# Joint opening of two key tiles from quarter pieces, six unsplit gate halves, and output by two queues, in a streaming-encoder layer

## The edit

- The first four halves become K0 and K1 interleaved (both first halves, then both second halves). The first unit is loaded in four quarter pieces between the first x tiles, split piece by piece, and each x column is used for both tiles as it comes, in two banks of their own (`first_tiles`, `tile_bank`).
- All squares go to ScalarE (six buffers) and all their sums to VectorE; GpSimd has no part in the opening. The norm's product follows half 4 instead of half 2, and the own halves are spread differently among the tiles.
- Six halves of G are not split: `whole_columns` multiplies them in float32, two products for each half, straight from the ring.
- The four stores go out by two queues, SP and ScalarE's, in another order.

```diff
-POOL_SQ = list(range(0, KT, 2))
-ACT_SQ = list(range(1, KT, 2))
-SQ_AFTER = [5, 12]
+SQUARES = 6
+EARLY_SQ = {4: 0, 6: 1, 8: 2, 10: 3, 12: 4}
...
-for (_kind, _h), _follow in zip([(_kind, _h) for _kind in "KF" for _h in range(HEADS)],
-                                [(0, 0), (0, 4), (4, 0)] + [(2, 2), (3, 2), (2, 3)] * 2 + [(2, 2), (3, 2), (3, 0)] + [(0, 0)] * 4):
+OF += [("K", _h, _k) for _k in range(2) for _h in range(2)]
+for (_kind, _h), _follow in zip([(_kind, _h) for _kind in "KF" for _h in range(HEADS)][2:],
+                                [(0, 4), (4, 3)] + [(3, 2), (2, 3), (2, 2)] * 2 + [(3, 2), (4, 0)] + [(0, 0)] * 4):
     for _k in range(2):
         OF.append((_kind, _h, _k))
         OF += [_own.pop(0) for _ in range(_follow[_k])]
...
+WHOLE = {("G", 0, 5), ("G", 1, 5), ("G", 2, 3), ("G", 2, 6), ("G", 3, 4), ("G", 3, 5)}
+SPLIT_HALVES = [_n for _n in range(HALVES) if OF[_n] not in WHOLE]
+SPLITS = {_n: _i for _i, _n in enumerate(SPLIT_HALVES)}
...
+KEYS_AT = []
 for _h in range(HEADS):
     SC_AT.append(max([LAST["K", _h] + 2, AQ_T[_h // GH] + 1] + [x + 2 for x in SC_AT[-1:]]))
+    KEYS_AT.append(max([LAST["K", _h] + 1] + [x + 1 for x in SC_AT[_h - 2:_h - 1] if _h >= 2]))
...
-            if n < 4:
-                return first_in[n], 16
+            if 2 <= n < 4:
+                return first_in[n - 2], 16
...
+        def high_part(n):
+            return w_hi[SPLITS[n] % NHIGH][:]
...
+        def tile_bank(t):
+
+            return bank[4 + t if t < 2 else t % 2]
...
-            load_x(0)
-            load_half(0)
-            for i in range(1, 4):
-                load_x(i)
-            load_half(1)
+            def load_piece(i, part):
+                cols = slice(i * HW + part * HW // 2, i * HW + (part + 1) * HW // 2)
+                sp.dma_start(ring[0][:, cols], w_all[0][:, cols]).then_inc(piece_in[2 * part + i], 16)
+
+            for part in range(2):
+                load_x(part)
+                load_piece(0, part)
+                load_piece(1, part)
+            load_x(2)
+            load_x(3)
+            load_half(2)
+            load_half(3)
             for i in range(4, 8):
                 load_x(i)
-            load_half(2)
-            load_half(3)
...
-            for i in range(DC):
+            for i, done in ((2, res_dve), (0, res_act)):
                 cols = slice(S * i, S * i + S)
-                sp.wait_ge(*((res_act, i + 1) if i < 2 else (res_dve, i - 1)))
+                sp.wait_ge(done, 1)
                 sp.dma_start(outT[:, cols], h[0:OWN, cols]).then_inc(stored, 16)
...
-            nc.gpsimd.memset(sq_sum[0][:], 0.0).then_inc(sq_added[0], 1)
-            for i, m in enumerate(POOL_SQ):
-                pool.wait_ge(x_in[m // 2], 16)
-                pool.wait_ge(sq_added[0], i + 1)
-                nc.gpsimd.tensor_tensor(sq[0][:], xs[:, m, :], xs[:, m, :], ALU.mult).then_inc(sq_ready[0], 1)
-                pool.wait_ge(sq_ready[0], i + 1)
-                nc.gpsimd.tensor_tensor(sq_sum[0][:], sq_sum[0][:], sq[0][:], ALU.add).then_inc(sq_added[0], 1)
...
-                if n >= NHIGH:
-                    act.wait_ge(half_done, n - NHIGH + 1)
-                nc.scalar.activation(w_hi[n % NHIGH][:], raw(n), ACT.Copy).then_inc(hi_ready, 1)
+                if SPLITS[n] >= NHIGH:
+                    act.wait_ge(half_done, SPLIT_HALVES[SPLITS[n] - NHIGH] + 1)
+                nc.scalar.activation(high_part(n), raw(n), ACT.Copy).then_inc(hi_ready, 1)
...
+            def high_piece(i, part):
+                cols = slice(part * HW // 2, (part + 1) * HW // 2)
+                act.wait_ge(piece_in[2 * part + i], 16)
+                nc.scalar.activation(w_hi[i][:, cols], raw(i)[:, cols], ACT.Copy).then_inc((piece_hi, hi_ready)[part], 1)
...
             def square(m):
-                i = ACT_SQ.index(m)
-                if i >= 2:
-                    act.wait_ge(sq_added[1], i)
-                nc.scalar.activation(sq[1 + i % 2][:], xs[:, m, :], ACT.Square).then_inc(sq_ready[1], 1)
+                if m >= SQUARES:
+                    act.wait_ge(sq_added, max(1, m - SQUARES))
+                nc.scalar.activation(sq[m % SQUARES][:], xs[:, m, :], ACT.Square).then_inc(sq_ready, 1)
...
-                if m == 1:
-                    high(0)
-                if m == 9:
-                    high(1)
-                if m in SQ_AFTER:
-                    square(ACT_SQ[SQ_AFTER.index(m)])
-            high(2)
-            for m in ACT_SQ[len(SQ_AFTER):]:
+                if m == 0:
+                    high_piece(0, 0)
+                    high_piece(1, 0)
+                if m == 3:
+                    high_piece(0, 1)
+                    high_piece(1, 1)
+                if m == 7:
+                    high(2)
+                    high(3)
+                if m in EARLY_SQ:
+                    square(EARLY_SQ[m])
+            for m in range(len(EARLY_SQ), 8):
                 square(m)
-            high(3)
+            high(4)
+            for m in range(8, 12):
+                square(m)
+            high(5)
+            for m in range(12, KT):
+                square(m)
...
-            high(4)
-            high(5)
             high(6)
...
-                if 6 < n + AHEAD < HALVES and n > 1:
+                if 6 < n + AHEAD < HALVES and n > 1 and n + AHEAD in SPLITS:
                     high(n + AHEAD)
...
+            for i, done in ((1, res_act), (3, res_dve)):
+                cols = slice(S * i, S * i + S)
+                act.wait_ge(done, 2)
+                act.dma_start(outT[:, cols], h[0:OWN, cols]).then_inc(stored, 16)
...
-                dve.wait_ge(hi_ready, n + 1)
-                nc.vector.tensor_tensor(low_part(n), raw(n), w_hi[n % NHIGH][:].bitcast(F32),
+                dve.wait_ge(hi_ready, SPLITS[n] + 1)
+                nc.vector.tensor_tensor(low_part(n), raw(n), high_part(n).bitcast(F32),
                                         ALU.subtract).then_inc(lo_ready, 1)
...
+            def low_piece(i, part):
+                cols = slice(part * HW // 2, (part + 1) * HW // 2)
+                dve.wait_ge(*((piece_hi, i + 1) if part == 0 else (hi_ready, i + 1)))
+                nc.vector.tensor_tensor(low_part(i)[:, cols], raw(i)[:, cols], w_hi[i][:, cols].bitcast(F32),
+                                        ALU.subtract).then_inc((piece_lo, lo_ready)[part], 1)
...
-                nc.vector.tensor_tensor(dst[:], bank[t % 2][:], rstd[:], ALU.mult).then_inc(tile_read, 1)
...
-            nc.vector.memset(sq_sum[1][:], 0.0).then_inc(sq_added[1], 1)
-            def add_square(i):
-                dve.wait_ge(sq_ready[1], i + 1)
-                dve.wait_ge(sq_added[1], i + 1)
-                nc.vector.tensor_tensor(sq_sum[1][:], sq_sum[1][:], sq[1 + i % 2][:], ALU.add).then_inc(sq_added[1], 1)
+            def add_square(m):
+                dve.wait_ge(sq_ready, m + 1)
+                if m > 1:
+                    dve.wait_ge(sq_added, m - 1)
+                nc.vector.tensor_tensor(sq_sum[:], sq[0][:] if m == 1 else sq_sum[:], sq[m % SQUARES][:],
+                                        ALU.add).then_inc(sq_added, 1)
             for m in range(KT):
                 window_low(m)
-                if m == 1:
-                    low(0)
-                if m == 9:
-                    low(1)
-                if m in SQ_AFTER:
-                    add_square(SQ_AFTER.index(m))
-            low(2)
-            for i in range(len(SQ_AFTER), len(ACT_SQ)):
-                add_square(i)
-
-            dve.wait_ge(sq_added[0], len(POOL_SQ) + 1)
-            dve.wait_ge(sq_added[1], len(ACT_SQ) + 1)
-            nc.vector.tensor_tensor(sq_sum[1][:], sq_sum[1][:], sq_sum[0][:], ALU.add).then_inc(sq_added[1], 1)
-            low(3)
+                if m == 0:
+                    low_piece(0, 0)
+                    low_piece(1, 0)
+                if m == 3:
+                    low_piece(0, 1)
+                    low_piece(1, 1)
+                if m == 7:
+                    low(2)
+                    low(3)
+            for m in range(1, 8):
+                add_square(m)
             low(4)
+            for m in range(8, 12):
+                add_square(m)
             low(5)
+            for m in range(12, KT):
+                add_square(m)
             low(6)
...
-                    if n == LAST["K", hd] + 1:
+                    if n == KEYS_AT[hd]:
                         keys(hd)
...
-                if 6 < n + AHEAD < HALVES and n > 1 and n != LAST["D", DC - 1]:
+                if 6 < n + AHEAD < HALVES and n > 1 and n != LAST["D", DC - 1] and n + AHEAD in SPLITS:
                     low(n + AHEAD)
...
             def window_tile(n, kind, i, k):
                 t = i + (HEADS if kind == "F" else 0)
-                out = bank[t % 2][:]
-                if k == 0 and t >= 2:
+                out = tile_bank(t)[:]
+                if k == 0 and t >= 4:
                     pe.wait_ge(tile_read, t - 1)
```

(76 more changed lines are left out.)

## The computation

```python
a = rmsnorm(h, norm_mix)                       # h: (512, 2048), float32
hq, hf, hi, hg, aq, ak, av = split(a @ w_in)   # 7 parts of 1024 columns
y = concat([hgrn2_mixer(hq, hf, hi, hg, lb, hg_norm), chunk_attention(aq, ak, av, rel_bias)])
h = h + y @ w_out
h = h + conv_ffn(rmsnorm(h, norm_ffn), w_up, conv_w, conv_b, w_down)   # inner width 5632
gate = sigmoid(rmsnorm(h, norm_ple) @ w_ple_gate)
h = h + gate * (p @ w_ple_proj)
out = rmsnorm(h, final_norm)
```

## Baseline

| | before |
|---|---|
| time, median of 3 runs | 989.72 us (987.75 to 990.14) |
| the profiled execution: its own time / its span | 983.92 us / 982.1 us |
| spans of the eight cores | 972.1 to 982.1 us |
| PE, DVE, ACT, POOL busy | 93%, 70%, 58%, 13% |
| chain that ended last, by engine | PE 53%, DVE 29%, DMA 9%, ACT 6% |
| read from HBM by the core | 239.77 MB, mean 245 GB/s |

### One profiled run, no edit

The page is one execution under the profiler, slowest core; times in us unless marked ns, Lnnn a source line. Parts: engine busy times, 40 slices in busy tenths (PEclk is TensorE's granted clock), DMA queues, the critical chain, the costliest instruction groups (busy, mean ns, idle before and its releaser), DMA issues.

```text
span 982.1 us, 10868 instructions; the slowest of 8 cores (972.1 to 982.1 us)
## 1 busy us (share of the span) xinstructions
PE 917.2 (93%) x4106; PEld 630.0 (64%) x4106; DVE 689.1 (70%) x759; ACT 572.8 (58%) x743; POOL 125.1 (13%) x93
## 2 busy tenths in 40 slices
PE   3899999999999999999999999999999998998775
PEld 2666777777888888888865555555555554555343
DVE  7885565765663423232269989889999999999887
ACT  5363455556221113212267788888888887976786
POOL 6300000000000000000000033333333332000013
PEclk9899999999999999999999999999999999998999
DMA  9973454655221235254799999999999999999991
GB/s 262 290 246 132 168 211 175 214 190 196 87 85 44 86 124 177 86 171 170 249 292 342 345 338 340 339 343 332 341 337 345 334 343 336 338 341 339 330 340 57
DMA packets 35374, 241.00 MB, mean 245 GB/s; under 512 B 4470, under 2 KB 4854, under 8 KB 7158
## 3 DMA queue, kind: packets, MB, share of 16 engines
q1 hardware_dynamic: 33872, 237.52, 71.1%
q10 hardware_dynamic: 1450, 2.80, 1.2%
HBM read 239.77 MB, written 0.52 MB: 245 GB/s over the span
## 4 chain that ended last, share of the span: by engine, by line
PE 53%; DVE 29%; DMA 9%; ACT 6%; issue 3%; ACTq 1%; SPq 0%; DVEq 0%
DVE ring_lo L841 21%; DMA ring<-in_weights 7%; PE bank L1211 6%; PE bank L1213 6%; PE bank L1212 6%; PE bank L1192 5%; PE bank L1194 5%; PE bank L1193 5%; PE bank L1225 4%; PE bank L1227 4%; PE bank L1226 4%; ACT w_hi L549 3%; DVE spare_lo L841 3%; ACT tap L672 2%; DVE a_lo L846 2%
## 5 line engine op out<-in xcount | busy, mean ns | idle before, releaser
L841 DVE TENSOR_TENSOR ring_lo<-ring,w_hi 128x1024 fp32r<-128x1024 f32 x388 | 475.1, 1263 | 178.5 <-ACT w_hi L549 177.1
L549 ACT ACTIVATE w_hi<-ring 128x1024 fp32r<-128x1024 f32 x388 | 391.7, 1056 | 238.1 <-PE bank L1213 107.7
L1225 PE MATMUL bank<-w_hi,n_hi 128*66 128x512 f32 x352 | 139.0, 395 | 0.5 <-DVE n_lo L1041 0.5
L1226 PE MATMUL bank<-w_hi,n_lo 128*66 128x512 f32 x352 | 138.3, 393 | 0.0
L1192 PE MATMUL bank<-a_hi,w_hi 128*128 128x512 f32 x256 | 105.3, 411 | 18.8 <-DVE ring_lo L841 14.4
L516 POOL TENSOR_TENSOR tap<-tap,tap 128x256 f32<-128x256 f32 x22 | 36.3, 1651 | 669.9 <-DVE tap L1051 669.9
L1227 PE MATMUL bank<-ring_lo,n_hi 128*66 128x512 f32 x292 | 114.9, 394 | 0.0
L1193 PE MATMUL bank<-a_lo,w_hi 128*128 128x512 f32 x256 | 101.8, 398 | 0.0
L1194 PE MATMUL bank<-a_hi,ring_lo 128*128 128x512 f32 x256 | 101.7, 397 | 0.0
L1211 PE MATMUL bank<-w_hi,a_hi 128*128 128x512 f32 x256 | 101.4, 396 | 0.0
L1212 PE MATMUL bank<-w_hi,a_lo 128*128 128x512 f32 x256 | 99.6, 389 | 0.0
(11 more groups left out here) (207 smaller groups left out, 1168.6 us busy)
## 6 DMA issues: line engine op xcount, KB each, us to landing
ring<-in_weights SPq DMA_DIRECT2D x191, 1024.0 KB, 17.5
spare<-in_weights SPq DMA_DIRECT2D x28, 1024.0 KB, 15.9
xs<-in_x SPq DMA_DIRECT2D x8, 512.0 KB, 11.6
ring<-in_weights SPq DMA_DIRECT2D x6, 512.0 KB, 17.2
bias<-in_bias ACTq DMA_DIRECT2D x1, 1056.0 KB
h<-in_x_own ACTq DMA_DIRECT2D x1, 528.0 KB
gain_row<-in_gain_rows ACTq DMA_DIRECT2D x1, 512.0 KB, 9.5
out_t<-h SPq DMA_DIRECT2D x4, 128.0 KB, 2.4
```

The costliest lines, as they stand in the source:

```text
L549: nc.scalar.activation(w_hi[n % NHIGH][:], raw(n), ACT.Copy).then_inc(hi_ready, 1)
L841: nc.vector.tensor_tensor(low_part(n), raw(n), w_hi[n % NHIGH][:].bitcast(F32), ALU.subtract).then_inc(lo_ready, 1)
L1225: nc.tensor.matmul(out, x_hi[:, kt, t0:t1], hi, start=kt == 0, stop=False)
L1226: nc.tensor.matmul(out, x_lo[:, kt, t0:t1], hi, start=False, stop=False)
```

## Expected

The prediction took the matrix engine as the bound until about 455 us and the weight stream from 500 us. Its sum was 989.7 - 13 - 5 - 0.5 = about 971 us, 80% range 964 to 980.

## On the chip

Faster: a run takes 1.3% less time than it did.

| | before | after |
|---|---|---|
| time, median of five runs | 989.31 us (987.75 to 990.14) | 975.57 us (four of them 974.15 to 976.09) |
| ratio after / before | | 0.9865, 95% interval 0.9846 to 0.9883 |
| the profiled execution: own time / span | 983.92 / 982.1 us | 974.97 / 973.2 us |
| PE, DVE, ACT, POOL busy | 93%, 70%, 58%, 13% | 94%, 69%, 59%, 10% |

The ratio is worth 13.4 us of 989.3. One execution after, at 1018.27 us, was disturbed (two cores took some 40 us longer than the rest, at a lower clock) and is left out. The two spans differ by only 8.9 us, because the execution of before that was profiled was some 4 us faster than any that was timed. What the change did to the time is read from the ratio; the traces tell where.

What follows compares the result with a forecast made beforehand.

Steps and rivals of the forecast that it cites:

- 13 us in the opening: Opening: each arriving column feeds six products instead of three, GpSimd is out; the state of 57 us comes 13 us earlier.
- 5 us at the end: End: six fewer lows take up to 7 us off VectorE; whole halves cost 1.7 us against 0.9 to 1.4; net 5.
- half a microsecond for the stores: End: the second store queue saves half a microsecond.
- the first product: Opening: the first matrix product, waiting until 10.76 us before, starts from about 9.5 us.
- the 96 products of the two tiles: Opening: at 0.225 us each, with some slow-clock microseconds, the first 96 products end near 34 us.
- the state of 57 us: Opening: the point after which the matrix engine hardly stops, at 57 us before, is reached near 44 us.
- the low parts of the columns: Opening: 1.55 us each while GpSimd squares beside VectorE, 0.69 us once it is done; GpSimd is out after the change.
- the own halves: Opening: the normalization still makes them wait, till about 50 us, but two more tile halves are done by then.
- The lead: Weight stream: finished halves release loads, so whatever the opening saves should bring the whole stream forward.

## Afterwards

### Why the prediction was right in its sum's larger part and wrong in its smaller

The forecast was 971 us, from 13 us in the opening, 5 us at the end and half a microsecond for the stores; measured were 975.6 us, a ratio of 0.9865 or 13.4 us of the 18.5. The time lies inside the range of 964 to 980 us, and what it misses of 971 is the end.

**The main cause is the opening, and it was sized right.** With the opening alone changed, all gate halves split and all stores on one queue as before, the kernel took 0.9869 of the time before (0.9851 to 0.9886): the same as the whole change. The first product of the mixer's levels, a mark that both kernels pass, starts 13.0 us earlier (251.87 to 238.87 us on the profiled cores; 12.1 us as the mean of eight), and the first sum of the down projection at 820.31 instead of 833.34 us. Most steps behind it came too: the first product was forecast at about 9.5 us and started at 8.35, the 96 products of the two tiles were to end near 34 us and ended at 34.6, the state of 57 us was to be reached near 44 and was reached at about 45 (118 products and the norm's), and the low parts of the columns fell from 1.55 to about 0.7 us with GpSimd idle. One did not: the own halves (the projections of the core's own tokens) were to wait for the norm till about 50 us, but the third key tile kept TensorE busy until 52.00 us and they started without a wait. On the low parts the Trainium skill (GPSIMD Engine Reference, Specifications) says that GpSimd shares its SBUF interfaces with VectorE and collides with VectorE instructions that have two SBUF inputs. The traces agree: this subtraction has two such inputs, and with the squares back on GpSimd it took 1.32 us on average instead of 0.75.

**Why 13 us and not less.** The opening has two parts that need each other. One is to feed the first two tiles earlier: doing the first tile whole before the second made the level mark 2.9 us later, giving only the squares of the even columns back to GpSimd 1.8 us, both together 10.2 us (2.6, 1.8 and 9.3 us as means of eight cores). The other is to have the third key tile's two halves in hand while the norm is computed: with four own halves put ahead of it again, TensorE stood 5.5 us before the norm's product, ran at a granted clock of 0.76 between 36 and 57 us, and lost 7.7 us, although the two tiles were as early as in the changed kernel. 10.2 and 7.7 are more than the 13.0 that they make together.

A delay of the two tiles is absorbed up to some 4 us, because the changed kernel has that much slack right behind them: on the profiled core TensorE waits 1.26 us for a low part and 1.38 us for the sum of squares, and from the norm's product to the first own half it takes 9.05 us, partly at the lower clock, where 7.35 us were enough when the tiles came late and nothing had to be waited for. As means of eight cores the two tiles end 6.6 us later when done one after the other, 4.4 us later with GpSimd squaring, and 13.3 us later with both; 4.0, 2.6 and 4.0 us of that are gone at the level mark. So the delays themselves nearly add up, and each single one hides in the same slack. The times say the same less sharply: against the opening alone on the same chip the single ones cost 3.8 and 2.4 us and both together 9.4, each uncertain by 2 to 3 us. The forecast had both parts, but as one number; that single pieces of the feeding would cost so little alone was not foreseen. How much the quarter pieces of the first unit are worth by themselves was not tried.

**The lead was to reach the end through the weight stream, and did.** The loads ran at a share of 1.00 and 339 GB/s from 500 to 600 us after the change, as before at 337, and started earlier because halves were finished earlier. In the pair of profiled executions 9 us are left at the end. But from 600 to 833 us the stream ran at 338 to 340 GB/s on the eight cores before and at 336 to 338 after, and the profiled execution of before took 983.92 us where the timed ones took 987.75 to 990.14. Both figures of before are those of the chip of the experiments (338 to 340 GB/s with the opening alone, 983.8 us for the kernel before), so the pair may come from two chips; which it was is not known. With the opening alone the same chip timed both kernels, and 12.9 us were left (0.9869 of 983.8 us).

**The step that failed is the 5 us of the end.** The forecast took up to 7 us off VectorE for six dropped low parts and set against it only the matrix time of the whole halves, 1.7 us each against 0.9 to 1.4, as if VectorE alone were what ended last. It measured 0: ratio 0.9865 with the whole halves and the second store queue, 0.9869 without them, and 16.4 us from the last weight packet to the end either way (means of eight cores). The queue on VectorE did go, but TensorE had no slack beside it: in the kernel before, its last product ended only 0.21 to 0.27 us ahead of ScalarE's next step, which the work behind the low parts held up until then, so no more than that could be won unless TensorE, too, ended earlier. After the change the last gate chunk took TensorE 13.0 us instead of 12.0, since its two float32 halves took 3.65 us just when the last weights had landed, and ScalarE stood idle for 2.93 us until TensorE was through. The other four whole halves lie in the first three chunks, where the loads still ran at a share of 1.00 (337 GB/s from 880 to 940 us, before and after). With the six halves' products made cheap (fp32r, 0.23 us each, on data that lie ready, so that those halves' share of the gate is left out) the kernel took 0.9833 of the time before, 3 us less, and the time from the last weight packet to the end fell from 16.4 to 13.8 us. So some 3 us are won when both engines are relieved, and the float32 products keep them back; what dropping the low parts would bring with TensorE's time unchanged was not run. The Trainium skill (FP8 and Floating Point Precision, TensorE Precision Notes) states four passes for a true float32 product. The traces agree, with about 0.91 us for one (3.65 us for four) against 0.23 us. The term was mis-sized in its net, not in its price (0.86 us for a float32 product in the forecast): the low parts that were saved did not lie alone on the path.

**The stores.** Half a microsecond was forecast without a row. From the start of the last row's write to the end of the span it was 4.97 us before, 4.98 with the opening alone and one store queue, and 4.74 after (means of eight cores): some 0.2 us are there in the traces, too little for the times to show.

### What to carry to other kernels

When an opening is limited by arriving data, let each arriving column feed as many products as there is bank space for, and put work that does not need the global result (here another key tile) into the time in which that result is computed; test the parts together as well as one by one, since slack hides a single one: here 1.8 and 2.9 us alone, 10.2 together. Before work is moved off an engine at the end of a kernel, look at what the engine that takes it has free in exactly those microseconds: six low parts less on VectorE won nothing, because TensorE ended within 0.3 us of that queue and the float32 products made it 1 us longer in the last chunk; with TensorE relieved too, 3 us were won.

### What was not expected of the hardware

TensorE's granted clock differs between the kernels: in the opening before, with gaps of up to 3.7 us between the products, it was 0.80 from 10.8 to 36 us, and 1.00 after the change, where the longest gap was 1.3 us; with the own halves first it fell to 0.76 between 36 and 57 us behind a gap of 5.5 us, and the norm's float32 product then took 2.08 us instead of 1.13. In these stretches products start every 0.43 us at the lower level (1.2 GHz) and every 0.23 us at the upper one (2.4 GHz). What the lower clock alone cost is not shown: TensorE was waiting for low parts in the same stretches. In the changed kernel, behind its two waits of 1.3 and 1.4 us, the way from the norm's product to the first own half took 9.05 us at a clock that fell for part of it, and 7.35 us at the upper level in the run that did one tile after the other: 1.7 us on the profiled cores, 0.7 as the mean of eight.
